# First two modulation vectors computed as columns, x loaded first, bias table written later

**Trace summary.** The page is one execution under the profiler, slowest core; times in us unless marked ns, Lnnn a source line. Parts: engine busy times, 40 slices in busy tenths (PEclk is TensorE's granted clock), DMA queues, the critical chain, the costliest instruction groups (busy, mean ns, idle before and its releaser), DMA issues.

```text
span 3358.8 us, 49554 instructions
## 1 busy us (share of the span) xinstructions
PE 3259.7 (97%) x20192; PEld 3002.8 (89%) x20192; DVE 1475.8 (44%) x2057; ACT 904.0 (27%) x1278; POOL 287.4 (9%) x365
## 2 busy tenths in 40 slices
PE   8999999999999999999999999999999999999999
PEld 5999999976879999999999999868687786999999
DVE  3564634257554655624652524343342434422223
ACT  3112113235354211214212214222222222322222
POOL 1000001012001000001000001030200203000001
PEclk8999999999999999999999999999999999999999
DMA  8443422221101443422442222212122121122221
GB/s 202 155 157 113 150 65 73 81 70 23 59 1 64 145 151 119 161 76 68 147 149 75 94 69 72 96 38 85 54 82 69 44 88 38 57 81 70 77 73 69
DMA packets 84778, 299.37 MB, mean 89 GB/s; under 512 B 10384, under 2 KB 12720, under 8 KB 83985
## 3 DMA queue, kind: packets, MB, share of 16 engines
q1 hardware_dynamic: 57888, 206.77, 18.3%
q0 software_dynamic: 20560, 73.84, 8.0%
q10 hardware_dynamic: 6176, 16.54, 1.4%
HBM read 289.62 MB, written 8.44 MB: 89 GB/s over the span
## 4 chain that ended last, share of the span: by engine, by line
PE 89%; DVE 3%; issue 2%; ACT 2%; DMA 2%; POOL 1%; SPq 0%; ACTq 0%; DVEq 0%; POOLq 0%
PE ps L1177 37%; PE ps L1160 29%; PE ps L1353 11%; PE ps L1407 2%; PE ps L1202 2%; PE ps L1382 2%; PE ps L1568 1%; PE ps L1559 1%; ACT tmp_g L486 1%; DMA ada<-in_ada 1%; PE ps L1395 1%; PE ps L1547 1%; PE ps L1210 1%; DMA mhalf<-in_mhalf 1%; PE ps L1215 1%
## 5 line engine op out<-in xcount | busy, mean ns | idle before, releaser
L1177 PE MATMUL ps<-h,w 128*128 128x320 f32 x8928 | 1339.5, 312 | 26.9 <-DVE w L764 10.8
L1177 PEld LDWEIGHTS ps<-h,w 128*128 128x128 f32 x8928 | 1326.1, 190 | 35.3 <-issue 13.0
L1160 PE MATMUL ps<-g,w 128*128 128x320 f32 x5376 | 809.4, 312 | 5.8 <-DVE g L1123 5.8
L1160 PEld LDWEIGHTS ps<-g,w 128*128 128x128 f32 x5376 | 801.5, 191 | 7.7 <-issue 7.7
L764 DVE TENSOR_TENSOR w<-raw,w 128x1024 fp32r<-128x1024 f32 x383 | 459.4, 1221 | 281.6 <-ACT w L461 277.4
L461 ACT ACTIVATE w<-raw 128x1024 fp32r<-128x1024 f32 x207 | 216.2, 1061 | 607.6 <-PE ps L1160 473.3
L1353 PE MATMUL ps<-w,h 128*128 128x512 f32 x1596 | 367.9, 391 | 5.1 <-ACT rv L708 3.1
L1353 PEld LDWEIGHTS ps<-w,h 128*128 128x128 f32 x1596 | 298.1, 188 | 68.5 <-issue 4.7
L859 DVE TENSOR_TENSOR tmp_g<-tmp_s,ps 128x640 f32<-128x640 f32 x88 | 72.3, 822 | 603.4 <-ACT tmp_s L502 603.4
L502 ACT ACTIVATE tmp_s<-ps 128x640 f32<-128x640 f32 x88 | 62.1, 706 | 903.3 <-PE ps L1177 903.3
L782 DVE SCALAR_TENSOR_TENSOR acc<-ada,sc,acc 128x1024 f32<-128x1024 f32 x224 | 273.8, 1280 | 1.5 <-DMA ada<-in_ada 1.5
(11 more groups left out here) (160 smaller groups left out, 1982.0 us busy)
## 6 DMA issues: line engine op xcount, KB each, us to landing
raw<-in_ws SPq DMA_DIRECT2D x383, 512.0 KB, 3.7
ada<-in_ada POOLq DMA_DIRECT2D x132, 512.0 KB, 4.0
ada<-in_ada ACTq DMA_DIRECT2D x6, 1024.0 KB, 17.0
rst<-in_state ACTq DMA_DIRECT2D x4, 1024.0 KB, 4.9
out_new_state<-rsx ACTq DMA_DIRECT2D x8, 512.0 KB, 2.6
bias<-rp_rep POOLq DMA_DIRECT2D x16, 224.0 KB, 4.3
x<-in_xT SPq DMA_DIRECT2D x1, 2560.0 KB, 25.9
rp_rep<-in_rpb POOLq DMA_DIRECT2D x1, 930.0 KB, 37.0
```

Source lines behind the costliest of these rows:

```text
L1160: mm = pe.matmul(pair_half(pr, half, width), w2[:, slot, wi, at:at + cols], rhs(k, ri)[:, half * width:(half + 1) * width], start=(k == 0 ...
L1177: mm = pe.matmul(pair_half(pr, half), w2[:, n % RING, wi, k * P:(k + 1) * P], h2[:, k, ri, half * HT:(half + 1) * HT], start=(k == 0 and w ...
```

**Timings so far.**

- median of 3 runs: 3356.33 us
- span of the profiled execution: 3358.8 us
- TensorE matmuls busy: 3259.7 us (97%)
- VectorE busy: 1475.8 us (44%)
- x issued, first square of it starts: 6.18 us, 32.07 us
- all DMA engines together, 5 to 35 us: 404 to 428 GB/s
- first FFN matmul (line 1177): 62.75 us
- idle of TensorE before its matmul at 99.38 us: 7.65 us, released by the weight split of VectorE
- VectorE's wait for the first ring block, until 89.22 us: 8.66 us
- line 1202, 16 matmul records of 1 column at 126.53 us: 1.84 us
- line 1177, 96 records of 320 columns at 62.75 us: 14.33 us

**Computes.**

```python
def _adaln(cvec, w, b):
    m = jax.nn.silu(cvec) @ w + b
    return m.reshape(cvec.shape[0], 1, N_MOD, D_MODEL)      # N_MOD = 9, D_MODEL = 1024

def _modulate(x, mod, s, g):
    h = _rms_norm(x, g)
    return h * (1 + mod[:, :, 3 * s + 1]) + mod[:, :, 3 * s]  # vector 1 scales, vector 0 shifts
```

**Modification.** Vectors 1 and 0 are computed in that order, each with the block as the stationary operand, in 128 x 128 pieces, and the two columns of `sc` streamed; so the result stands in columns at once, and the copy and the turning are gone. The constants are awaited ahead of these matmuls. The norm's square sums go in after block 10 of the 16, its broadcast after block 15, and the keep-warm matmuls are ten in place of seventeen. x is issued ahead of the constants. The streamed weights are issued once the eighth block of ScalarE's queue is there, in place of the sixth. The last two blocks lie in another place in memory. `rp_rep` is written after 24 more blocks.

```diff
+FIRST_VECTORS = [*range(KD, 2 * KD), *range(KD)]
+FIRST_BANK = {1: 3, 0: 2}
...
             sp.dma_start(cc, a["cc"]).then_inc(cc_ld, 16)
+            sp.dma_start(x, a["xT"]).then_inc(x_ld, 16)
             for dst, name in ((ident, "ident"), (ones, "ones"), (rope_mla, "rope_mla"), (colmask, "colmask"),
...
-            sp.wait_ge(ada1_load[0], 16)
-            sp.dma_start(x, a["xT"]).then_inc(x_ld, 16)
-            sp.wait_ge(ada1_load[2], 16)
+            sp.wait_ge(ada1_load[3], 16)
             for n in range(RING):
                 load(n, n)
...
-            ada_until(0, ADA_RING)
+            for b in range(ADA_RING):
+                pool.dma_start(ada[:, b, :], a["ada"][FIRST_VECTORS[b]]).then_inc(ada_load[b], 16)
             norm_pow(0)
 
+            ada_loop(2 * KD, 5 * 8)
             pool.dma_start(a["rp_rep"].rearrange("r (e w) -> r e w", w=RPW),
                            a["rpb"].rearrange("r (o w) -> r o w", o=1).to_broadcast([NAH * RPR, RP_REP, RPW])
                            ).then_inc(rp_rep, 16)
-            ada_loop(2 * KD, 8 * 8)
+            ada_loop(5 * 8, 8 * 8)
...
-            for j in range(2):
-                act.wait_ge(ada_op, 16 * (j + 1))
-                act.activation(acc[0:2, j, :], bank2(j)[0:2, :], ACT.Copy).then_inc(ada_rowc, 1)
...
+            def first_vector(j, nth):
+
+                dve.wait_ge(ada_mm, nth)
+                src = ps[:, FIRST_BANK[j], 0:16].rearrange("p (m s) -> p m s", s=2)
+                dve.tensor_tensor(mod[:, j, :, :], src, adab[:, j, :].rearrange("p (m o) -> p m o", o=1)
+                                  .to_broadcast([P, KD, 2]), ALU.add).then_inc(ada_ev, 1)
...
                 if nn == 0:
-                    for j in range(2):
-                        ada_out(j, 7 - 2 * j, 0)
-                dve.wait_ge(ada_ev, NMOD * l + 3 * s + 2)
+                    rstd_diag(NT, nn + 1, n_var, n_pow, n_diag, 0)
+                    first_vector(1, 1)
+                dve.wait_ge(ada_ev, NMOD * l + 3 * s + 2 if nn else 1)
...
                 dve.wait_ge(n_rb, nn + 1)
+                if nn == 0:
+                    for k in range(2):
+                        dve.tensor_tensor(tmp_s[:, k, :], x[:, k, :], pair(2), ALU.mult)
+                    first_vector(0, 2)
...
+            def first_vectors(i0, i1):
+
+                for i in range(i0, i1):
+                    pe.wait_ge(ada_load[i] if i < ADA_RING else ada1_load[(i - ADA_RING) // 2], 16)
+                    src = (ada[:, i, :] if i < ADA_RING else ada1_g[:, i - ADA_RING, :] if i < 2 * KD - 2
+                           else ada1_w[:, i - (2 * KD - 2), :])
+                    j, k = 1 - i // KD, i % KD
+                    for m in range(KD):
+                        mm = pe.matmul(ps[:, FIRST_BANK[j], 2 * m:2 * m + 2], src[:, m * P:(m + 1) * P], sc[:, k, :],
+                                       start=(k == 0 and m == 0), stop=(k == KD - 1), skip_group_check=True)
+                    mm.then_inc(ada_op, 2)
+                    if k == KD - 1:
+                        pe.matmul(ps[:, FIRST_BANK[j], 16:17], ident, ones[:, 0:1], start=False, stop=True,
+                                  skip_group_check=True).then_inc(ada_mm, 1)
+
             pe.wait_ge(sc_done, 1)
-            for j in range(2):
-                for k in range(KD):
-                    b = KD * j + k
-                    pe.wait_ge(ada_load[b] if b < ADA_RING else ada1_load[(b - ADA_RING) // 2], 16)
-                    src = ada[:, b, :] if b < ADA_RING else ada1[:, b - ADA_RING, :]
-                    for c in range(2):
-                        mm = pe.matmul(ps[0:2, 2 * j + c, :], sc[:, k, :], src[:, c * 512:(c + 1) * 512],
-                                       start=(k == 0), stop=(k == KD - 1))
-                    mm.then_inc(ada_op, 2)
             pe.wait_ge(const_ld, 144)
+            first_vectors(0, KD + 2)
             norm_sum(0)
-            for j in range(2):
-                pe.wait_ge(ada_rowc, j + 1)
-                for m in range(KD):
-                    mm = pe.matmul(ps[:, 7 - 2 * j, 2 * m:2 * m + 2], acc[0:2, j, m * P:(m + 1) * P],
-                                   ident[0:2, 0:2], start=True, stop=True)
-                mm.then_inc(ada_mm, 1)
-            norm_rb(0)
+            first_vectors(KD + 2, 2 * KD - 1)
+            pe.wait_ge(n_diag, 1)
+            broadcast_rstd(2).then_inc(n_rb, 1)
+            first_vectors(2 * KD - 1, 2 * KD)
+            keep_warm(10)
             ffn(0, 0)
```

More of the change, by code:

```diff
@@ L110, in build @@
         raw = place("raw", RING * BW).rearrange("p (r c) -> p r c", r=RING)
+        w2_at = cursor[0]
         w2 = place("w2", RING * 2 * BW, f32r).rearrange("p (r s c) -> p r s c", r=RING, s=2)
@@ L145, in build @@
         f_at = g_at + 8 * 2 * T * 4
-        ada1 = place("ada1", ADA1 * BW, at=g_at).rearrange("p (b c) -> p b c", b=ADA1)
+        ada1_g = place("ada1_g", (ADA1 - 2) * BW, at=g_at).rearrange("p (b c) -> p b c", b=ADA1 - 2)
+        ada1_w = place("ada1_w", 2 * BW, at=w2_at + 2 * 2 * BW * 4).rearrange("p (b c) -> p b c", b=2)
         tmp_s = place("tmp_s", 2 * T, at=f_at).rearrange("p (a t) -> p a t", a=2)
@@ L231, in build @@
         ada1_load = [sem(f"ada1_load{i}") for i in range(ADA1 // 2)]
-        ada_rowc = sem("ada_rowc")
         silu_done = sem("silu_done")
@@ L518, in _ @@
             for b in range(0, ADA1, 2):
-                act.dma_start(ada1[:, b:b + 2, :], a["ada"][ADA_RING + b:ADA_RING + b + 2].rearrange("b p c -> p b c")
+                first = FIRST_VECTORS[ADA_RING + b]
+                act.dma_start(ada1_g[:, b:b + 2, :] if b < ADA1 - 2 else ada1_w, a["ada"][first:first + 2].rearrange("b p c -> p b c")
                               ).then_inc(ada1_load[b // 2], 16)
@@ L816, in norm @@
                                        .to_broadcast([P, KD, 2]), ALU.mult))
-                rstd_diag(NT, nn + 1, n_var, n_pow, n_diag, 0)
+                if nn:
+                    rstd_diag(NT, nn + 1, n_var, n_pow, n_diag, 0)
                 dve.wait_ge(n_rb, nn + 1)
+                if nn == 0:
+                    for k in range(2):
+                        dve.tensor_tensor(tmp_s[:, k, :], x[:, k, :], pair(2), ALU.mult)
+                    first_vector(0, 2)
                 for k in range(KD + 1):
@@ L822, in norm @@
                             dve.wait_ge(n_h, 8 * nn + k - 1)
-                        dve.tensor_tensor(tmp_s[:, k % 2, :], x[:, k, :], pair(2), ALU.mult).then_inc(n_u, 1)
+                        if nn == 0 and k < 2:
+                            dve.memset(rsum[:, 2 * k:2 * k + 1], 0.0).then_inc(n_u, 1)
+                        else:
+                            dve.tensor_tensor(tmp_s[:, k % 2, :], x[:, k, :], pair(2), ALU.mult).then_inc(n_u, 1)
                     if k >= 1:
```

**Forecast.** TensorE was taken to wait for loads and the modulation chain in the first 100 us, then run without gaps. Plus 31 us before the FFN, minus 10 us for the write, made 21 us: 3376 us predicted, range 3349 to 3388.

**After the run.** Run time went up by 0.81%.

The changed kernel takes 3384.16 us (median of 4 runs, 3382.39 to 3387.41), the kernel before in the same comparison 3359.18 us (3352.59 to 3363.98). The ratio is 1.0081, with a 95% interval of 1.0065 to 1.0097: about 25 us slower by the medians, 22 to 33 us by the interval.

A forecast was written before the change was run, and what follows sets the result against it.

The forecast's parts named there:

- the column matmuls wait for the constants: Before the first FFN matmul: the new matmuls start when the last constant lands, about 31 us with x in front.
- the nearest rows: Price basis for the new matmuls: square sums, 206 ns a record, and turned rows, 218 ns, at granted clock 0.50.
- 53 us for 256 records: First modulation vectors: 16 blocks of 16 records each, 256 x 206 ns at a granted clock of 0.50.
- The strongest way to the other side: First vectors: clock stays full, 115 ns each, 29 us; FFN near 66 us, kernel 3349 us; faster was given 0.13.
- 10 us of return: First FFN: moving the bias table's write from ahead of the ada loads returns about 10 us.
- fit behind the first round without cost: Bias table's write, 24 loads later: it should fit behind the rest of the first FFN's round.
- The sum: Whole kernel: plus 31 us before the first FFN matmul, minus 10 us for the write, gives 21 us.
- The direction: Whole kernel: slower, given 0.65, against 0.22 for within 0.3% and 0.13 for faster.
- the first FFN matmul's time: Start of the first FFN: 31 + 53 + 4 + 2 + 4 = 94 us, against 62.75.
- small terms rounded down: Ahead of the first FFN matmul: square sums 4 us, broadcast 2 us, ten keep-warm matmuls 4 us.
- fed without gaps behind the first 100 us: Rest of the kernel: TensorE waits for loads and the modulation chain only in the first 100 us.

**Why the kernel became slower.**

**The main cause.** The first two modulation vectors were made by streaming their weights, 64 records of 512 columns at 0.43 us, which began at 9.6 us and ran beside the loads that bring the weights. The change makes them with the weights as the stationary operand and two columns streamed: 256 records. They were held behind the constants until 32.65 us, and then took 213 ns each, 54.6 us in all, at 1.2 GHz. A kernel with x loaded first, the streamed weights and the bias table's write later, but with the vectors still made as rows and the norm's matmuls where they were, took 3351.48 us, against 3384.16 us for the changed kernel; its first FFN matmul came at 64.71 us against 98.63 us. Of these 33.9 us, 17.4 are the later start (32.65 against 15.21 us) and 16.5 the longer way from there to the FFN (66.0 against 49.5 us).

**The start was put off by a wait.** The prediction said that the column matmuls wait for the constants, and that x in front of them moves their landing from 24.5 to about 31 us. Right in kind and 1.7 us too small: 32.65 us. Of its parts, the issue came later than it took (9.56 us for 5.67) and the way from issue to landing was shorter (23.0 us for 25.3). With the wait alone moved behind the seventh block the kernel took 3369.85 us, 14.3 us less, with the matmuls starting at 15.05 us, when the first block lands. With x alone put behind the constants again the matmuls started at 24.54 us and the kernel took 3377.55 us, 6.6 us less, a difference that is within the spread of the two comparisons; the earlier start is clear of it.

**The clock.** The prediction took the nearest rows, the square sums at 206 ns and a granted clock of 0.50, and forecast 53 us for 256 records. They took 54.6 us. The strongest way to the other side was that the clock stays full, at 115 ns a record. It did not. Forty matmuls of 128 columns put ahead brought the granted clock to 1.00; under the column matmuls, about 10 records a microsecond, it fell to 0.50 at about 46.2 us, with TensorE busy without a break, and the kernel took 3391.23 us. So the number of records is a cost at either level, about 28 us at 109 ns a record against 55 us, and the lower level doubles it.

The Trainium skill, "TensorE: Matmul & The Clock Gate", section "What's actually happening", says that "the default state is throttled, and activity releases the throttle". The trace before the change agrees for the wide matmuls: the weight loads of the first ones of 512 columns start 0.85 us apart, the later ones 0.43 us (timeline of the weight loads in the kernel before).

```profile
10.43 0.13 PEld L1303 LDWEIGHTS ps<-ada,sc 128*2 128x2 f32 x1 [0.72 <-issue]
11.28 0.13 PEld L1303 LDWEIGHTS ps<-ada,sc 128*2 128x2 f32 x1 [0.73 <-issue]
...
13.21 0.09 PEld L1303 LDWEIGHTS ps<-ada,sc 128*2 128x2 f32 x1 [0.34 <-issue]
13.64 0.09 PEld L1303 LDWEIGHTS ps<-ada,sc 128*2 128x2 f32 x1 [0.34 <-issue]
```

What the runs add is that in the changed kernel TensorE was busy with column matmuls alone for most of 66 us, and their pace stayed that of 1.2 GHz.

**The bias table's write.** The prediction put 10 us of return on it: the gap of 7.65 us that TensorE had ahead of its matmul at 99.38 us, and about 2 us of slower matmuls behind it. The trace of the changed kernel shows 10.25 us of return (35.9 us of delay at the first FFN matmul, 25.6 us some 53 us later). Moved alone in the kernel before, the write was worth 10.85 us at that place of the trace but only 7.8 us of the kernel's time (3348.25 against 3356.04 us). That it would fit behind the first round without cost was a little too hopeful, though no run shows that the write is to blame: where it now runs, TensorE has a gap of 1.03 us in that kernel and one of 1.32 us in the changed one, and the granted clock is at 0.50 for some microseconds in both.

**The sum.** The direction and the main mechanism were right. The term that was mis-sized is the first FFN matmul's time, 94 us forecast and 98.63 us measured: 1.7 us from the landing of the constants, 1.6 from the records of the columns, about 1 from the two matmuls that close the vectors and were not counted, and the rest from small terms rounded down. With the later FFN, 31 us, less the return of 10 us, the sum gives 21 us, or 3377 us; the forecast says 3376. Measured were 3384.16 us, 25 us above the kernel before. That the end meets the sum of the first 150 us so well (35.9 less 10.25 us is 25.6) is in part luck, as the next paragraph shows.

**What stays open.** The prediction took TensorE as fed without gaps behind the first 100 us. It is not quite: there is one of 1.67 us ahead of 255.26 us, for one. The distance of the two profiles goes from 25.6 us at the first round's one-column matmuls to 30.1 us at the start of the FFN's second round (255.26 against 285.32 us), to 32.3 us at 1439 us (1439.06 against 1471.31 us) and back to 24.9 us at the end. With the write alone moved, the gain goes from 10.85 us to 8.75, to 3.2 us at 1255.61 us of the kernel before (1252.38 us there), and is 10.8 us at the end of the two profiles. These moves were not followed. So the profiles show what the first 150 us cost and return; how much of the rest belongs to the change they do not show.

**What to carry to other kernels.**

Count a small-batch product by instructions, not by columns: turned so that its weights are stationary, it needs a load per 128 x 128 piece and streams almost nothing. In these runs that made 256 records in place of 64, and TensorE's clock did not stay up under them, so a chain of such matmuls in front of everything is priced at the lower level. Wide matmuls between them kept the clock up while they lasted, but they took as long as the narrow ones, 111 ns a record, and the kernel with them was the slowest of all (3404.12 us). When a wait moves in front of a loop that used to run under the loads, look at what lands last in it: here the last of nine constants, 8 KB, held TensorE for 17.6 us, 8.1 of them because a 2560 KB tensor stood in front.

**What the runs showed of the hardware.**

The granted clock fell without any idle time. In the kernel with forty 128-column matmuls in front and one more behind each 128 x 128 piece, it stayed at 1.00 from 44 to 78 us, 111 ns a record. It fell to 0.50 at 79 us, within 20 records of one column, and the same mixture ran at 0.50 for the next 32 us. It went up at about 116 us, in the mixture again, behind the broadcast's four records of 320 columns at 113.11 us. So what held the clock up did not bring it back. That the broadcast did is not shown: in the kernel with only the forty in front, the same four records came at 96.27 us with column matmuls behind them, and the clock was still 0.50 at 105 us. The windows of TensorE in the kernel with the mixture:

```profile
110.00:115.00 5.00, 5.00 (x20) 0.50 0.11 44
115.00:120.00 5.00, 5.00 (x40) 0.88 0.36 108
```

The column of the granted clock was wrong ahead of its first change. In the changed kernel it shows 1.00 throughout the column matmuls, while their pace is that of 1.2 GHz. A window of all engines there (length, PE, PEld, DVE, ACT, POOL, granted clock, DMA share, GB/s):

```profile
40.00:45.00 5.00, 5.00 (x25) 5.00 (x25) 2.26 (x4) 3.37 (x4) 0.00 (x0) 1.00 0.00 0
```

These are 5 records a microsecond, the pace of the kernel with the forty wide matmuls in front where its clock reads 0.50 (48 in 10 us). The Trainium skill, "TensorE: Matmul & The Clock Gate", section "Seeing it yourself", warns that the trace's clock events have been "observed to be unreliable". The changed kernel's trace agrees; what settled the level was the length of the same broadcast, 2.48 us there and 2.50 us where the clock reads 0.50.

At the end of the first FFN round, while the bias table's write runs in its new place (issued at 245.2 us in the changed kernel, 40.6 us to landing), TensorE has a gap that the profile puts down to "issue": 1.32 us in the changed kernel, 1.03 with the write alone moved, 4.72 with x first and the vectors still made as rows. There is none with x behind the constants, none with the wait alone moved behind the seventh block, and none in the two kernels with wide matmuls. The windows of TensorE in the changed kernel:

```profile
274.00:276.00 2.00, 1.56 (x14) 0.99 1.05 150
276.00:278.00 2.00, 1.12 (x6) 0.50 0.80 228
...
285.00:290.00 5.00, 4.68 (x19) 0.54 0.42 149
```

The clock stood at 0.50 for some 13 us from there on. The gap is not needed for that. With the write alone moved the clock fell at about 241.5 us, before the gap began at 241.85 us. With the wait alone moved it fell at about 260.4 us while TensorE was busy, in the same stretch of 12 records of one column and 6 of 320 (windows of TensorE there):

```profile
259.00:260.00 1.00, 1.00 (x10) 1.00 1.01 328
260.00:261.00 1.00, 1.00 (x9) 0.70 0.86 345
261.00:262.00 1.00, 1.00 (x5) 0.50 0.84 332
```

Why it falls there is open, and so is what makes the gap. That the write does is only suggested by their meeting in time; it was not tried, and four kernels with the write in its new place have no gap.
